# Half of the contraction of both key blocks moved beside the second half of the modulation

**Profiler page.** The page is one execution under the profiler, slowest core; times in us unless marked ns, Lnnn a source line. Parts: engine busy times, 40 slices in busy tenths (PEclk is TensorE's granted clock), DMA queues, the critical chain, the costliest instruction groups (busy, mean ns, idle before and its releaser), DMA issues.

```text
span 1036.6 us, 17106 instructions; the slowest of 8 cores (1020.9 to 1036.6 us)
## 1 busy us (share of the span) xinstructions
PE 928.7 (90%) x6436; PEld 677.0 (65%) x6436; DVE 545.9 (53%) x965; ACT 439.9 (42%) x955; POOL 559.8 (54%) x515
## 2 busy tenths in 40 slices
PE   1577788789999999999999998999888998898997
PEld 0122135667868787877878786678666887677764
DVE  1012354356664637455454637655874547546954
ACT  1222123534545454454545455633333333335743
POOL 2000236466757667576767767836763357634532
PEclk9989888889999999999999999999999999898999
DMA  8899984455655646555555646758788667888996
GB/s 228 256 311 279 305 252 102 105 143 120 153 128 130 170 123 173 147 148 137 150 148 132 175 120 192 225 169 250 223 190 268 182 198 246 220 225 247 274 299 213
DMA packets 145285, 200.98 MB, mean 194 GB/s; under 512 B 11293, under 2 KB 79126, under 8 KB 144564
## 3 DMA queue, kind: packets, MB, share of 16 engines
q1 hardware_dynamic: 136704, 184.59, 64.0%
q10 hardware_dynamic: 8052, 14.66, 4.8%
q0 software_dynamic: 448, 0.65, 0.6%
HBM read 197.20 MB, written 2.66 MB: 193 GB/s over the span
## 4 chain that ended last, share of the span: by engine, by line
PE 62%; DMA 15%; DVE 10%; POOL 6%; issue 3%; ACT 2%; SPq 0%; ACTq 0%; POOLq 0%; DVEq 0%
PE ps L1900 27%; PE ps L1924 15%; DMA wide_raw<-in_ada_w 10%; POOL wlo L608 3%; PE ps L1647 3%; PE ps L1893 3%; DMA raw<-in_w_in 3%; PE ps L1589 2%; PE ps L1919 2%; DVE wlo L608 1%; PE ps L1718 1%; PE ps L1705 1%; DMA late_raw<-in_w_out 1%; DVE xT L1380 1%; ACT whi L601 1%
## 5 line engine op out<-in xcount | busy, mean ns | idle before, releaser
L608 POOL TENSOR_TENSOR wlo<-raw,whi 128x512 fp32r<-128x512 f32 x190 | 261.2, 1384 | 182.0 <-ACT whi L601 181.7
L1900 PE MATMUL ps<-whi,H 128*128 128x512 f32 x876 | 324.3, 420 | 18.7 <-POOL wlo L608 10.6
L601 ACT ACTIVATE whi<-raw 128x512 fp32r<-128x512 f32 x279 | 171.7, 633 | 152.7 <-PE ps L1900 59.1
L1900 PEld LDWEIGHTS ps<-whi,H 128*128 128x128 f32 x876 | 167.4, 191 | 67.0 <-POOL wlo L608 16.4
L1900 PE MATMUL ps<-wlo,H 128*128 128x512 f32 x438 | 173.7, 397 | 0.0
L1924 PE MATMUL ps<-H,whi 128*128 128x512 f32 x352 | 120.5, 424 | 1.3 <-POOL wlo L608 1.3
L608 POOL TENSOR_TENSOR Ol<-raw,Oh 128x512 fp32r<-128x512 f32 x69 | 94.5, 1379 | 43.1 <-ACT Oh L601 42.8
L1893 PE MATMUL ps<-wide_raw,cz 128*32 128x512 f32 x256 | 71.6, 727 | 46.1 <-DMA wide_raw<-in_ada_w 44.8
L608 DVE TENSOR_TENSOR wlo<-raw,whi 128x512 fp32r<-128x512 f32 x89 | 79.7, 896 | 62.5 <-ACT whi L601 62.0
L1900 PEld LDWEIGHTS ps<-wlo,H 128*128 128x128 f32 x438 | 84.1, 192 | 16.8 <-issue 4.6
L1554 POOL TENSOR_TENSOR H<-xT,H 128x512 fp32r<-128x512 f32 x12 | 17.7, 1484 | 118.0 <-ACT H L905 118.0
(11 more groups left out here) (322 smaller groups left out, 1685.2 us busy)
## 6 DMA issues: line engine op xcount, KB each, us to landing
raw<-in_w_in SPq DMA_DIRECT2D x351, 256.0 KB, 3.8
wide_raw<-in_ada_w SPq DMA_DIRECT2D x64, 512.0 KB, 9.9
raw<-in_ada_w SPq DMA_DIRECT2D x43, 256.0 KB, 4.5
vB<-in_w_in SPq DMA_DIRECT2D x33, 256.0 KB, 4.5
late_raw<-in_w_out SPq DMA_DIRECT2D x32, 256.0 KB, 7.8
vB<-in_ada_w SPq DMA_DIRECT2D x21, 256.0 KB, 5.4
raw<-in_w_out SPq DMA_DIRECT2D x20, 256.0 KB, 7.3
late_raw<-in_w_proj_b SPq DMA_DIRECT2D x18, 256.0 KB, 6.1
```

The lines of the kernel that those rows point to most:

```text
L601: act.activation(for_split(part(n, 0), n), for_split(landing(n), n), ACT.Copy).then_inc(s["hi"], 1)
L608: eng.tensor_tensor(for_split(part(n, 1), n), for_split(landing(n), n), for_split(part(n, 0), n).bitcast(F32), ALU.subtract).then_inc(s[se ...
L1900: ins = mm(out, x, part(n, low), start=first and m == 0, stop=final and m == 2)
```

**Timings so far.**

| | us |
|---|---|
| median of 3 runs | 1041.27 (1039.58 to 1045.76) |
| the profiled execution | 1038.42 |
| span of its slowest core (core 5) | 1036.6 |
| spans of the 8 cores | 1020.9 to 1036.6 |
| TensorE busy in that span | 928.7 (90%) |
| VectorE, ScalarE, GpSimd busy | 545.9, 439.9, 559.8 |
| bytes moved, mean rate | 200.98 MB, 194 GB/s |
| chain that ended last, by engine | PE 62%, DMA 15%, DVE 10%, POOL 6%, issue 3%, ACT 2% |

**Computes.**

```python
mod = jax.nn.silu(c) @ ada_w + ada_b
shift, scale, gate = jnp.split(mod, 3, axis=-1)
h = rms_norm(x, norm_w) * (1 + scale[:, None, :]) + shift[:, None, :]
z = h @ w_in
(qkv_a, gate_a, b_a, a_a, q_b, k_b, v_b, gate_b, m_a, m_b) = jnp.split(z, _split_points(), axis=-1)
o_a, new_buf, s_new = gdn_branch(qkv_a, gate_a, b_a, a_a, conv_buf, s0, ...)   # 8 heads, blocks of 64 frames
q = rms_norm(q_b.reshape(Bsz, T, ATT_HEADS, ATT_HD), q_norm_w)
k = rms_norm(k_b.reshape(Bsz, T, ATT_HEADS, ATT_HD), k_norm_w)
v = v_b.reshape(Bsz, T, ATT_HEADS, ATT_HD)
o_b = band_attention(q, k, v, ...) * jax.nn.silu(gate_b)
merged = jax.nn.sigmoid(m_a) * (o_a @ w_proj_a) + jax.nn.sigmoid(m_b) * (o_b @ w_proj_b)
y = x + gate[:, None, :] * (merged @ w_out)
```

**Patch.** The first 8 of the 16 blocks k of both key blocks (b = 0 and 2) become "half" slots at the head of the list: 16 slots of 12 matmuls each. They are loaded between the modulation tiles 33 to 52, their low parts are all made by GpSimd, and TensorE multiplies them while the tiles c = 2 and 3 arrive. For c = 2 and 3 TensorE no longer multiplies the tiles: VectorE multiplies each (128 x 1024) by its column of silu(c) and adds it up in `asum`, which the turning matmuls then read. ScalarE copies the half sums to `vB`, and when the other half of a key block is done, they are added: by VectorE as it empties PSUM for two tiles of frames, by GpSimd (`k_join`) for the other two. The kv stage then has 48 kv slots, each followed by one fill slot and one or two gate slots. Landing buffers, PSUM banks and the places of a few steps are set anew.

```diff
@@ -56,6 +56,12 @@
 Q_COLS = P + 4
+HALVES, HALF_TILES = (0, 2), 8
+HALF = len(HALVES) * HALF_TILES
+FIRST_K = [HALF_TILES if b in HALVES else 0 for b in range(4)]
+KV_SLOTS = [("kv", b, k) for b in range(4) for k in range(FIRST_K[b], KT)]
...
@@ -69,7 +75,7 @@
             del fill[:count]
         return out
-    slots = []
+    slots = [("half", b, k) for b in HALVES for k in range(HALF_TILES)]
...
@@ -77,13 +83,12 @@
             units.insert(2, units.pop(4))
         slots += mixed(units, fill, [2] * 8 + [1] * 4)
     slots += block("own", 10) + block("own", 11)
-    fill = block("own", 12) + block("proj_a", 0, HEADS) + block("proj_a", 1, HEADS) + block("own", 13)
+    fill = block("own", 12) + block("proj_a", 0, HEADS) + block("own", 13) + block("proj_a", 1, HEADS)
     gates = [slot for c in range(4) for slot in block("gate", c)]
-    for i, slot in enumerate(slot for b in range(4) for slot in block("kv", b)):
-        fills = 1 if i < 24 or 28 <= i < 36 or 38 <= i < 54 else 0
-        count = 2 if 24 <= i < 28 else 0 if i in (28, 29) or i >= 62 else 1
-        slots += [slot] + fill[:fills] + gates[:count]
-        del fill[:fills], gates[:count]
+    for i, slot in enumerate(KV_SLOTS):
+        count = 2 if i % 3 == 2 else 1
+        slots += [slot, fill.pop(0)] + gates[:count]
+        del gates[:count]
...
-EARLY, EARLY_MORE = 6, 8
+ADA_PE = 2 * KT
+EARLY, EARLY_MORE = HALF + 6, HALF + 8
 HEAD0_LATE, GATES_LATE = 6, 14
...
+KEYS_FROM, VALUES_FROM = AT["kv", 1, 1], AT["kv", 3, 4]
+H_LANDINGS = (8, 9, *range(IN_H, LANDINGS))
+def landings(at):
+    if at > WINDOW_END:
+        return (*H_LANDINGS, *range(RAW), 6, 7, 10, 11)
+    if KEYS_FROM <= at <= LAST_SLOT["kv", 2] or at >= VALUES_FROM:
+        return (*range(RAW), *IN_VALUES)
+    return range(RAW)
...
@@ -246,7 +262,7 @@
 BAND = {
-    "q_square": -24, "q_mean": -21, "q_rsqrt": -20, "q_scale": -17, "k_square": 3, "k_mean": 6, "k_rsqrt": 8, "k_scale": 11, "k_cache": 14,
+    "q_square": -3, "q_mean": -1, "q_rsqrt": 0, "q_scale": 3, "k_join": 1, "k_square": 3, "k_mean": 6, "k_rsqrt": 8, "k_scale": 11, "k_cache": 14,
     "bias_load": 22, "bias": 23, "turn_kq": 27, "kT": 28, "score": 29, "soft": 31, "p_exp": 32, "p_inverse": 36,
...
-        PROJ_A_BANK, PROJ_BANK = (NAT, NAT, NAT, 0), (2, 3)
-        KV_ACT, KV_DVE = {0: (0, 1), 1: (0,)}, {0: (2, 3), 1: (1, 2, 3)}
+        SPREAD_AT = [V_AT[0] + 24, V_AT[0] + 30, V_AT[1] + 2, V_AT[1] + 6]
+        SPREAD_BANK = (TRN, TRN, NAT, NAT)
+        HALF_BANK = ((0, 1, 2, 3), (NAT, LEV, STA, 0))
+        PROJ_A_BANK, PROJ_BANK = (NAT, NAT, 0, 1), (2, 3)
+        KV_ACT, KV_DVE = {0: (2, 3), 1: (0,)}, {0: (0, 1), 1: (1, 2, 3)}
...
-                return vB[:, 1, LAND[n] - RAW_MORE, :]
+                return (kB if n < VALUES_FROM else vB)[:, 1, LAND[n] - RAW_MORE, :]
...
@@ -565,9 +590,11 @@
                     sp.wait_ge(s["o_lo"], HEADS)
                     sp.wait_ge(s["s_out"], 16 * HEADS)
                     sp.wait_ge(s["tails"], 3 * HEADS)
-                if LAND[n] >= IN_H:
+                if LAND[n] in IN_VALUES and n >= VALUES_FROM > LAND_BEFORE[n]:
+                    sp.wait_ge(s["k_sq"], T + 1)
+                if in_h(n):
                     if LAND_BEFORE[n] < 0:
-                        sp.wait_ge(s["used"], USED[AT["kv", 3, LAND[n] - IN_H]])
+                        sp.wait_ge(s["used"], USED[AT["kv", 3, H_LANDINGS.index(LAND[n])]])
                     sp.dma_start(landing(n), source(slot).rearrange("p (h n) -> p h n", h=2)).then_inc(arrival(n)[0], 16)
...
@@ -577,11 +604,17 @@
                 sp.dma_start(by_block(dst) if slot[0] == "unit" else dst, source(slot)).then_inc(arrival(n)[0], 16)
             for m, (c, k) in enumerate(ADA):
-                if m >= ADA_RING:
+                if ADA_RING <= m < ADA_RING + ADA_PE:
                     sp.wait_ge(s["ada_used"], m - ADA_RING + 1)
+                elif m >= ADA_RING:
+                    sp.wait_ge(s["ada_sum"], m - ADA_RING + 1 - ADA_PE)
                 sp.dma_start(wide_raw[:, m % ADA_RING, :], ada_w[k * P:(k + 1) * P, ADA_COL[c]:ADA_COL[c] + WIDE]).then_inc(ada_landed[m % ADA_RING], 16)
+                for n in range(HALF):
+                    if m == 33 + 13 * n // 10:
+                        load(n)
             for n in LOAD_ORDER:
-                load(n)
+                if n >= HALF:
+                    load(n)
         def h_ready(eng, k):
...
@@ -615,7 +648,7 @@
             link(dve.tensor_tensor(y, y, t, ALU.mult))
...
@@ -905,6 +938,11 @@
                 act.activation(Hh[:, k, :], xT[:, k, :], ACT.Copy).then_inc(s["h_hi"], 1)
+            def half_evac(i):
+                act.wait_ge(s["used"], USED[(i + 1) * HALF_TILES - 1])
+                for t in range(T):
+                    act.copy(vB[:, i, t, :], ps[:, HALF_BANK[i][t], :]).then_inc(s["half_free"], 1)
             def beta_rows():
                 act.wait_ge(s["gates"], GATE_STEP["ba_ps"])
...
@@ -953,12 +991,16 @@
                     act.activation(vecT[:, 0, 0:96], ps[:, STA, 0:96], ACT.Copy, scale=0.5)
                     act.copy(vecT[:, 0, 96:113], ps[:, STA, 96:113])
                     act.copy(vecT[:, 1, 0:104], ps[:, STA, P:P + 104])
-                if k == 0 and c:
+                if k == 0 and c in (1, 2):
                     mod_row(c - 1)
-                if m in H_PLACES:
-                    h_high(H_PLACES[m])
-            mod_row(3)
-            for n in range(EARLY):
+            for n in range(HALF):
+                split_hi(act, n)
+                if n < HALF_TILES:
+                    h_high(n)
+                if n == HALF_TILES + 2:
+                    half_evac(0)
+            half_evac(1)
+            for n in range(HALF, EARLY):
                 split_hi(act, n)
             for k in range(KT // 2, KT):
...
@@ -1148,7 +1190,7 @@
                         if b % 2:
                             dve.tensor_tensor(vB[:, b // 2, t, :], ps[:, t, :], ckt[:, t - 1, :], ALU.add).then_inc(s["kv_free_dve"], 1)
                         else:
-                            dve.tensor_copy(kB[:, b // 2, t, :], ps[:, t, :]).then_inc(s["kv_free_dve"], 1)
+                            dve.tensor_tensor(kB[:, b // 2, t, :], ps[:, t, :], vB[:, b // 2, t, :], ALU.add).then_inc(s["kv_free_dve"], 1)
                 return go
...
@@ -1379,22 +1421,29 @@
                         dve.wait_ge(s["row_load"], 16 * 6)
                 stt(xT[:, k, :], vmask[:, :], modT[:, k:k + 1], xT[:, k, :], ALU.mult, ALU.add).then_inc(s["h_full"], 1)
+            def ada_part(m, c, k):
+                dve.wait_ge(ada_landed[m % ADA_RING], 16 * (m // ADA_RING + 1))
+                total, rows_m = asum[:, c - 2, :], wide_raw[:, m % ADA_RING, :]
+                if k == 0:
+                    dve.tensor_scalar(total, rows_m, col(cv, k), None, ALU.mult).then_inc(s["ada_sum"], 1)
+                    return
+                dve.wait_ge(s["ada_sum"], m - ADA_PE)
+                stt(total, rows_m, col(cv, k), total, ALU.mult, ALU.add).then_inc(s["ada_sum"], 1)
             for m, (c, k) in enumerate(ADA):
                 if m < 8 * T:
                     x_norm(m // 8, m % 8)
-                if k == 0 and c:
+                if k == 0 and c in (1, 2):
                     mod_row(c - 1)
+                if m >= ADA_PE:
+                    ada_part(m, c, k)
                 if k == 3 and c:
                     mod_col(c - 1)
                 if m in H_PLACES:
                     h_block(H_PLACES[m])
-                if m in H_PLACES and m >= 53:
-                    h_scale(8 + 2 * ((m - 53) // 3))
-                    h_scale(9 + 2 * ((m - 53) // 3))
-            for k in (14, 15):
-                h_scale(k)
-            mod_row(3)
-            for n in range(EARLY):
+                if 52 <= m < 60:
+                    h_scale(m - 44)
+            for n in range(HALF, EARLY):
                 split_lo(dve, n, "lo_dve")
             mod_col(3)
...
@@ -1490,6 +1539,12 @@
                     pool.tensor_tensor(pB[:, t, :], kB[:, g, t, :], kB[:, g, t, :], mul).then_inc(s["k_sq"], 1)
                 return go
+            def k_join(g, t):
+                def go():
+                    pool.wait_ge(*kv_free(2 * g, t))
+                    link(pool.tensor_tensor(kB[:, g, t, :], kB[:, g, t, :], vB[:, g, t, :], ALU.add))
+                return go
             def k_cache(g, t):
...
@@ -1564,16 +1621,18 @@
             def gates_there():
                 pool.wait_ge(s["gates"], GATE_STEP["gates"])
             steps += [(PLACE[HEAD0] + GATES_LATE + 12, take_over), (PLACE[HEAD0] + GATES_LATE + 22, gates_there)]
-            for k in range(KT // 2):
-                h_low(k)
-            for n in range(EARLY):
+            for n in range(HALF):
+                split_lo(pool, n, "lo_pool")
+                if n < HALF_TILES:
+                    h_low(n)
+            for n in range(HALF, EARLY):
                 split_lo(pool, n, "lo_pool")
```

(90 more changed lines are left out.)

36 lines of the change are left out of this document (16 added, 20 removed).

**Outcome.** Slower: a run takes 1.5% more time than it did.

The changed kernel takes 1058.65 us (median of 4), the kernel before 1041.29 us beside it: the ratio is 1.0149, with a 95% interval of 1.010 to 1.020. It is slower by 1.5%, where 1017 us was forecast. In some executions, as in one of these four (1125.58 us), cores ran at a lower granted clock and took longer; ratios leave such executions out, and stage lengths leave out such cores.

The account below looks back on a forecast made before the run. Transfers were taken to bound the modulation and TensorE the key and value stage: 1041.3 - 44 (matmuls) + 12 (start) + 8 (waits) = 1017 us, range 1004 to 1034.

Parts of the forecast that it names:

- minus 44 us for 192 matmuls: Key and value stage: 16 slots of 12 matmuls leave, about 0.23 us each, so 44 us go where TensorE bounds.
- plus 12 for the start: Modulation stage: 14 us of added transfers, perhaps 4 us back, 2 us for VectorE; the start grows by 12 us.
- plus 8 for waits of a denser stage: Key and value stage: 160 loads for 720 matmuls, needing 277 GB/s and not 241; 8 us of new waits.
- 14 us, less 4 for a shorter way to the last column: Modulation: 16 more loads, 4.2 MB, cost 14 us; the sum already in SBUF saves perhaps 4 of 9 us.
- This term of 2 us: Modulation: VectorE should just keep up with 32 added sums while forming blocks of H; 2 us added.
- the 58 to 74 allowed for: Modulation: VectorE's 32 sums, twice as wide as gate sums of 0.90 to 1.16 us, take 58 to 74 us at most.
- strongest way to slower: VectorE falls behind in the modulation's second half, plus 28 us; denser stage stays at 230 GB/s, plus 25: 1050 us.
- 15% more bytes per matmul: Key and value stage: 176 loads for 912 matmuls become 160 for 720, so 15% more bytes per matmul.

**Why the forecast of 1017 us was wrong.**

The forecast was: minus 44 us for 192 matmuls out of a stage that TensorE bounds, plus 12 for the start, plus 8 for waits of a denser stage. The change made the kernel 1.5% slower (ratio 1.0149, interval 1.010 to 1.020). What it gained came about as forecast in size: the two stages in which the keys are formed are 44.6 us shorter. Two other terms failed. The start (until the last modulation column) costs 25.6 us and not 12, and the two stages in which the values are formed cost 26.8 us more and not 8.

**The matmuls that leave the key stages.** The key stages are shorter by 21.7 and 22.9 us. That this equals the 44 us of the forecast is in part luck. Some fill matmuls (three each, mixed between the others) moved on to the value stages as well, so 234 matmuls left, about 54 us at 0.233 us each; some 10 us of it did not come. The last head's small steps end inside the first key stage and have fewer matmuls beside them now; that this is where it went was not tried.

**The start: VectorE and GpSimd held each other up.** The forecast took the transfers as the bound (14 us, less 4 for a shorter way to the last column) and gave VectorE 2 us on top, saying that it should just keep up. This term of 2 us is the first step that failed. With 30 of VectorE's 32 sums narrowed to a quarter the last column comes at 159.7 us and not 172.7, so VectorE cost 11 to 13 us (other runs whose start was left as it was had it at 170.0 to 172.8). The sums by themselves were not too much. They were busy 48 us on one core, under the 58 to 74 allowed for. But VectorE also scales 16 blocks of H and shifts eight of them in that stretch, which the forecast named and did not price. At the lengths that these instructions have when GpSimd is idle (1.28 us a sum, 0.48 a scale step, 0.75 a shift step), all of them are 54 us; as they ran they were 75. The stretch was taken as about 80 us, but its 21 MB (32 tiles of the modulation and 16 new weight tiles) are 67 to 73 us at the forecast's own 289 to 314 GB/s: 54 us fit in, 75 do not.

What lengthened them is GpSimd. It makes the low part of each new weight tile and of each block of H in between, and one round of VectorE (sum, scale, shift) takes 4.3 us. With GpSimd's low parts of the new tiles narrowed to 32 columns, and VectorE's work untouched, the shift step takes 0.75 us and not 1.65 and a round 3.4 us. The start then falls from 173.2 to 159.8 us on the four cores compared, and the kernel takes 1037.14 us, ratio 0.9997. This is the only cause of the slowdown that the runs show: the change gave VectorE 32 sums and GpSimd 16 low parts in the same 70 us, and packed the blocks of H, one behind each modulation tile and no longer one behind every third. The scale step's 1.48 us does not come from the new low parts but from those of H, which the kernel before has too; there the same lengthening could be read, on core 5:

```profile
100.42 0.48 DVE L1371 TENSOR_SCALAR xT<-xT,hA 128x512 f32<-128x512 f32 x1
100.94 0.75 DVE L1380 SCALAR_TENSOR_TENSOR xT<-vmask,modT,xT 128x512 f32<-128x512 f32 x1
101.61 1.51 DVE L1371 TENSOR_SCALAR xT<-xT,hA 128x512 f32<-128x512 f32 x1
103.15 1.63 DVE L1380 SCALAR_TENSOR_TENSOR xT<-vmask,modT,xT 128x512 f32<-128x512 f32 x1
```

GpSimd's first two low parts of H run there from 101.25 to 104.23 us. The kernel before could afford it, as VectorE stood idle between the blocks.

The other 12.6 us of the start stay when the sums are narrowed. The forecast had 10 for transfers and the shorter way. The DMA is busy 0.86 to 0.95 in that run, so the transfers can account for most of them, but VectorE and TensorE hold them up in places as well, and the shares were not separated.

The Trainium skill, page "SBUF — State Buffer", section "Who interferes with whom", says that a VectorE instruction with two SBUF inputs contends with a GpSimd instruction that reads SBUF, and that one in a two-port mode does too, where whoever issues first has the shared ports for its whole instruction and the other fully blocks. This trace agrees in that the scale step, which starts after GpSimd's instruction, goes from 0.48 to 1.48 us and ends some 0.3 us after that instruction.

The forecast's own strongest way to slower named VectorE falling behind, with 28 us at the start, and 25 given back in the dense stages, 1050 us in all. The first half came near, with 25.6 us, of which VectorE made 11 to 13. The second half has the right size (26.8 us) by luck: it was to come from a DMA that stays at 230 GB/s, and the runs do not show the DMA as the cause.

**The value stages: 8 us forecast, 27 measured.** This is the second term that failed, and the larger miss. The values of heads 0 to 3 take 77.3 us and not 70.4, those of heads 4 to 7 take 87.1 and not 67.3. The forecast spread 15% more bytes per matmul evenly over the stages and asked only whether the DMA's rate would suffice. The rate was about the same as before (230 and 225 GB/s in the two stages, then 247 and 222, on one core). On that core TensorE is busy 14 us more and idle 11 us more, and its waits for low parts that GpSimd makes rise from 9.6 to 20.5 us. What the runs say of the 27 us:
- 9.1 us go when the bias is loaded once for all heads. GpSimd, which makes low parts of the weights and in the same queue builds each head's bias, stood 27 us (18 us before the change, on one core) waiting for these loads. So only a part of the 9.1 us is new with the change; how much was not measured.
- Some 6 us go with 10.2 MB less of gate tiles (tiles that VectorE sums and TensorE does not need); part of it may be the same wait, as GpSimd's wait for the bias falls too (27.2 to 17.3 us on one core).
- Nothing goes when low parts move from GpSimd to VectorE (165.4 us against 164.4): the wait changes its name from GpSimd (21.5 us) to VectorE (17.1).
- By count the stages hold 39 matmuls more than before, 9 us, and 26 tiles more. But next to nothing goes when 12 gate tiles (164.3 us) or 12 fill tiles with their 36 matmuls (163.4 us) are moved out of them.

The last two points say that the length of a value stage does not follow simply from how much any one engine or the DMA has to do there. What fits is that it follows the steps on the keys and scores that stand in it, through queues which each engine works off in order; but this was only argued. The cause of the larger part of the 27 us stays open. A wait for the join of the half sums is there, but small: 1.6 us on one core, 2.4 on another. The rest may lie in the normalisation of the queries that now stands at the stage's beginning, or in the first slots of the last value stage, which have six landing buffers where they had ten. None of these was tried alone.

**Together.** By the means of the cores the forecast was minus 24 us and the measured difference is plus 11.4: the start misses by 13.6 us (25.6 and not 12), keys and values by 18.2 (minus 17.8 and not minus 36), and the heads and the tail, put at nothing, add 1.4 and 2.2. The medians of the slowest core differ by 17.4.

**What to carry to other kernels.**

- Work moved beside another stage is priced by that stage's engines as they run together. Before adding to VectorE and GpSimd in the same stretch, look in the trace for the same VectorE instruction with GpSimd busy and with it idle; here the ratio was up to 3, and the kernel before already showed it.
- "TensorE waits for engine X" names the last link. Moving the work to another engine is a cheap test; when the wait only changes its name, look further up, at loads and at steps in the same queue.
- A small load in the middle of an engine's queue (128 KB of bias for each of eight heads, 25 us of waits on one core) holds up what stands behind it. Ask of every such wait what is queued there, and try the same edit on the kernel before, to see what of it belongs to the change.

**What was not expected of the hardware.**

- VectorE's `tensor_scalar` of 128x512 took 0.48 us alone and 1.48 us beside GpSimd, its `scalar_tensor_tensor` of the same size 0.75 and 1.65 us, and that of 128x1024 1.28 and 2.1 us.
- TensorE's granted clock (core 2 of the changed kernel) was at its lower level, 1.2 GHz, from 91 to 111 us, and TensorE was busy 7.9 of those 20 us, as it waited 11 us for the first block of H. From 112 to 160 us it was at 2.4 GHz, and TensorE was busy 40 of 48.
